# A transformer layer on eight cores: squares folded by VectorE, and weight loads that wait for a transposing transfer

**Profile.** How to read it: one execution, slowest core, us unless ns; L and a number is a source line. 1 busy time by engine, 2 the same in 40 slices (tenths; PEclk the granted TensorE clock), 3 DMA queues, 4 the chain that set the end, 5 groups by cost and what they waited for, 6 DMA issues and landing times.

```text
span 1196.6 us, 18145 instructions; the slowest of 8 cores (1180.8 to 1196.6 us)
## 1 busy us (share of the span) xinstructions
PE 1165.3 (97%) x6617; PEld 579.5 (48%) x6617; DVE 517.9 (43%) x911; ACT 403.8 (34%) x553; POOL 188.6 (16%) x217
## 2 busy tenths in 40 slices
PE   6999999999999899999799999999999999999997
PEld 4566666665544344444344444444444444444444
DVE  3422332244455643366535356642667331331326
ACT  3311011133365422557023365323472123102114
POOL 0010000000002331034200014321143000000000
PEclk8999999999999999999899999999999999999999
DMA  8599333443546538656455566466556354664644
GB/s 175 108 173 192 75 54 71 85 76 67 85 78 98 88 63 138 109 89 86 63 91 98 88 97 88 87 110 115 80 94 107 54 86 71 110 120 80 117 97 141
DMA packets 55205, 116.81 MB, mean 98 GB/s; under 512 B 21152, under 2 KB 27728, under 8 KB 55120
## 3 DMA queue, kind: packets, MB, share of 16 engines
q0 software_dynamic: 23648, 90.58, 46.3%
q1 hardware_dynamic: 30272, 24.51, 8.9%
q10 hardware_dynamic: 1200, 0.56, 0.2%
HBM read 193.60 MB, written 8.41 MB: 169 GB/s over the span
## 4 chain that ended last, share of the span: by engine, by line
PE 89%; DMA 5%; DVE 3%; issue 1%; ACT 1%; POOL 0%; SPq 0%; DVEq 0%; ACTq 0%; POOLq 0%
PE psf L704 24%; PE psf L708 24%; PE psf L728 24%; PE ps_m L910 5%; DMA pc_sb<-pn_sb 3%; PE ps_m L831 2%; PE ps_m L854 2%; PE ps_m L843 2%; DVE hm_sb L1086 1%; DMA x_sb<-xT 1%; PE ps_m L765 1%; PE ps_m L816 1%; PE ps_m L870 1%; PE ps_m L885 1%; DMA rs_sb<-row 1%
## 5 line engine op out<-in xcount | busy, mean ns | idle before, releaser
L704 PE MATMUL psf<-h_sb,wf_sb 128*128 128x512 bf16 (+1 forms) x1464 | 324.4, 364 | 0.0
L708 PE MATMUL psf<-h_sb,wf_sb 128*128 128x512 bf16 (+1 forms) x1464 | 324.1, 364 | 0.0
L728 PE MATMUL psf<-a_sb,wf_sb 128*128 128x512 bf16 (+2 forms) x1606 | 315.6, 355 | 0.0
L1107 DVE TENSOR_TENSOR a_sb<-silu_sb,psf 128x512 bf16<-128x512 bf16 (+1 forms) x198 | 127.2, 642 | 408.9 <-PE psf L708 304.9
L996 ACT ACTIVATE silu_sb<-psf 128x512 bf16<-128x512 f32 (+1 forms) x198 | 110.9, 561 | 390.6 <-PE psf L704 383.2
L728 PEld LDWEIGHTS psf<-a_sb,wf_sb 128*128 128x128 bf16 x1606 | 153.5, 98 | 150.4 <-issue 6.7
L708 PEld LDWEIGHTS psf<-h_sb,wf_sb 128*128 128x128 bf16 x1464 | 143.3, 98 | 151.0
L704 PEld LDWEIGHTS psf<-h_sb,wf_sb 128*128 128x128 bf16 x1464 | 140.2, 98 | 145.7 <-issue 3.4
L1116 DVE SCALAR_TENSOR_TENSOR x_sb<-psf,x_sb 128x512 f32<-128x512 f32 (+2 forms) x152 | 91.2, 605 | 151.3 <-PE psf L728 151.0
L591 POOL DMA_DIRECT2D wf_sb<-wup x84 | 45.4, 540 | 487.8 <-PE psf L708 312.8
L996 ACT ACT_TABLE_LOAD x44 | 56.5, 1283 | 70.0 <-PE psf L704 69.6
(11 more groups left out here) (106 smaller groups left out, 786.8 us busy)
## 6 DMA issues: line engine op xcount, KB each, us to landing
wf_sb<-wup POOLq DMA_DIRECT2D x84, 512.0 KB, 5.8
wf_sb<-wdn POOLq DMA_DIRECT2D x31, 704.0 KB, 8.0
wm_sb<-win POOLq DMA_DIRECT2D x24, 512.0 KB, 7.1
wm_sb<-wout POOLq DMA_DIRECT2D x16, 512.0 KB, 5.8
outT<-x_sb SPq DMA_DIRECT2D x24, 256.0 KB, 3.6
x_sb<-xT SPq DMA_DIRECT2D x2, 2048.0 KB, 20.6
x_sb<-xT SPq DMA_DIRECT2D x8, 384.0 KB, 12.2
rs_sb<-row SPq DMA_DIRECT2D x12, 256.0 KB, 3.5
```

The costliest lines, as they stand in the source:

```text
L704: m = pe.h.matmul(pg[:, 0:n], w[:, 0, d, :], h_sb[:, d, c0:c0 + n], start=d == 0, stop=d == 7)
L708: m = pe.h.matmul(pu[:, 0:n], w[:, 1, d, :], h_sb[:, d, c0:c0 + n], start=d == 0, stop=d == 7)
L728: m = pe.h.matmul(po[:, 0:n], w[:, l, k * 128:(k + 1) * 128], a_sb[:, l, c0:c0 + n], start=l == 0, stop=l == 10)
L1107: dve.h.tensor_tensor(a_sb[:, lf % 11, c0:c0 + n], silu_sb[:, g % 2, 0:n], BANK["up", g][:, 0:n], ALU.mult).then_inc(d_a, 1)
```

**Starting point.**

| what | before |
|---|---|
| time, median of 3 runs | 1201.3 us (1200.98 to 1314.66) |
| the profiled execution, its own time | 1198.47 us |
| its span, on the slowest core (core 5) | 1196.6 us |
| spans of the eight cores | 1180.8 to 1196.6 us |
| TensorE busy | 1165.3 us, 97% |
| VectorE busy | 517.9 us, 43% |
| ScalarE busy | 403.8 us, 34% |
| GpSimd busy | 188.6 us, 16% |
| chain that ended last | TensorE 89%, DMA 5%, VectorE 3% |
| of it, the transposing transfers (pc_sb<-pn_sb) | 3% |

**Computes.**

```python
x = x + 0.5 * swiglu(rmsnorm(x, ffn1_norm_g), ...)
h = rmsnorm(x, mix_norm_g)
q, k, v, zg = jnp.split(h @ w_in + b_in, ...)
y_attn = sliding_window_sink_attention(q, k, v, sinks)   # blocks of 128 queries, 256 keys, 8 heads of 64
y_gmlp = chunked_spatial_gating(gelu(zg), ...)           # chunks of 128
y = concat([rmsnorm(y_attn, attn_out_norm_g), rmsnorm(y_gmlp, gmlp_out_norm_g)])   # 512 + 512 features
x = x + (y @ w_out + b_out)
x = x + 0.5 * swiglu(rmsnorm(x, ffn2_norm_g), ...)
return rmsnorm(x, final_norm_g)
```

**Change tried.** GpSimd's division moves from the slot of N to a step D of its own, one slot later in nearly all blocks. From the first division on, GpSimd waits before each weight load until all transposing transfers of the divisions that it has made have landed. VectorE adds the four squares of each half in two steps (step fold), one slot after the squares; the sums over features become one matmul of 256 columns in place of eight of 128, one slot later, and the scaling follows a slot later in most blocks.

```diff
-LAG = {"S": 0, "C1": 1, "X": 4, "N": 4, "gm": 6, "T": 6, "M": 8, "PV": 10, "sq": 10, "st": 11, "ap": 12}
+LAG = {"S": 0, "C1": 1, "X": 4, "N": 4, "D": 5, "gm": 6, "T": 6, "M": 8, "PV": 10, "sq": 10, "fold": 11, "st": 12,
+       "ap": 13}
 BLOCKS = {
-    0: [LAG, LAG, LAG | {"M": 9, "PV": 11, "sq": 13, "st": 14, "ap": 15},
-        LAG | {"X": 5, "N": 5, "gm": 6, "T": 8, "M": 10, "PV": 12, "sq": 14, "st": 15, "ap": 16}],
-    1: [LAG, LAG, LAG, LAG | {"M": 8, "PV": 10, "sq": 12, "st": 13, "ap": 14}],
+    0: [LAG, LAG, LAG | {"M": 9, "PV": 11, "sq": 12, "fold": 13, "st": 14, "ap": 15},
+        LAG | {"X": 5, "N": 5, "gm": 6, "T": 8, "M": 10, "PV": 12, "sq": 13, "fold": 14, "st": 15, "ap": 16}],
+    1: [LAG, LAG, LAG, LAG | {"M": 9, "PV": 11, "sq": 11, "fold": 12, "st": 13, "ap": 14}],
 }
...
+        slots[at["D"]][0:0] = [("D", n)]
+        slots[at["fold"]][0:0] = [("fold", n)]
...
-        do = {"N": divided, "ap": ap}
+        do = {"D": divided, "ap": ap}
...
+        divisions = 0
         for i, step in enumerate(ORDER):
             if step[0] in do:
                 do[step[0]](step)
+                divisions += step[0] == "D"
             while later and later[0][0] == i:
                 _, _, u, after = later.pop(0)
+                if divisions:
+                    pool.wait_ge(t_in, 16 * divisions)
                 for s in after:
                     pool.wait_ge(DONE_BY[s[0]], PER_STEP.get(s[0], 1) * NO[s])
                 load(u)
...
             if key[0] == "y":
-                for half in range(2):
-                    s = SQ_SLOT[key, half]
-                    pe.wait_ge(*SQ_DONE[key, half])
-                    for r in range(4):
-                        m = pe.h.matmul(pq[:, half * 128:half * 128 + 128], ones_sb[:, :],
-                                        sq_sb[:, s, r * 128:(r + 1) * 128], start=r == 0, stop=r == 3)
+                s = SQ_SLOT[key, 0]
+                pe.wait_ge(d_f1, key[1] + 1)
+                m = pe.h.matmul(pq[:, 0:256].rearrange("p (a t) -> p a t", a=2), ones_sb[:, :],
+                                sq_sb[:, s:s + 2, 0:128], start=True, stop=True)
                 last = True
...
+        def fold(step):
+            n = step[1]
+            s = SQ_SLOT[("y", n), 0]
+            assert SQ_SLOT[("y", n), 1] == s + 1
+            dve.wait_ge(*SQ_DONE[("y", n), 1])
+            dve.h.tensor_tensor(sq_sb[:, s:s + 2, 0:256], sq_sb[:, s:s + 2, 0:256], sq_sb[:, s:s + 2, 256:512],
+                                ALU.add).then_inc(d_f2, 1)
+            dve.wait_ge(d_f2, n + 1)
+            dve.h.tensor_tensor(sq_sb[:, s:s + 2, 0:128], sq_sb[:, s:s + 2, 0:128], sq_sb[:, s:s + 2, 128:256],
+                                ALU.add).then_inc(d_f1, 1)
```

More of the change, by code:

```diff
@@ L330, in build_program @@
     d_yg, d_wo, d_far, d_sq, d_sk = [semaphore(n) for n in ("d_yg", "d_wo", "d_far", "d_sq", "d_sk")]
+    d_f2, d_f1 = [semaphore(n) for n in ("d_f2", "d_f1")]
     g_pn, g_yg, g_ap = [semaphore(n) for n in ("g_pn", "g_yg", "g_ap")]
@@ L1221, in program_dve @@
         do = {"sq": sq, "ap": ap, "up": up, "dn": dn, "bp": bp, "v": v, "z": z, "ln": ln, "C": shifted, "N": summed,
-              "M": masked, "gm": gm, "wo": wo}
+              "M": masked, "gm": gm, "fold": fold, "wo": wo}
         dve.h.memset(brow_sb[:, :], 0.0).then_inc(d_con, 1)
```

**Outcome.** New time over old: 1.0131, so slower.

The changed kernel takes 1216.4 us (median of 4 runs, 1215.21 to 1217.51) where the kernel before takes 1201.14 (the three runs above and one more); the ratio of the fast runs is 1.0131, with a 95% interval of 1.0114 to 1.0149. It is 1.3% slower, and the prediction was 1183.

A forecast was written before the change was run, and what follows sets the result against it. The prediction took TensorE, busy for 97% of the span, to bound the kernel. From 1201.3 us it took 13 for held loads and 5.4 for fewer matmuls, giving 1183 us, range 1174 to 1199.

The forecast's parts named there:

- nothing on the path: VectorE's adding of squares, about 0.5 us a block, some 8 us in all, claimed to cost the span nothing.
- The held loads: GpSimd's weight loads kept back until transfers land: TensorE's waits for masked probabilities go, 13 us saved.
- The danger that the prediction named: Weights land after TensorE wants them, 2 us lost per block, about 1228 us; slower by over 2% given 0.05.
- One sum for eight: TensorE's sums of squares: one matmul of about 0.11 us replaces eight taking 0.45, saving 5.4 us over 16 blocks.

**Why the prediction of 1183 us was wrong.**

The prediction said that TensorE bounds the kernel, that holding weight loads during the transposing transfers would give back 13 us, that one sum in place of eight matmuls in each of 16 blocks would give 5.4 us, and that VectorE would pay for adding the squares (the fold) off the path, "with a slot of slack ahead of the sums: nothing on the path". The time went to 1216.4 us instead, from 1201.1.

**The held loads: right.** With them alone the kernel took 1183.6 us. The transfers landed in at most 6.3 us, where one had taken 17.8 before, and the 11.8 us of waits for masked probabilities went. The 13 us can't be checked to the microsecond: the kernel before took 1201.1 us in the runs of the result and 1195.1 to 1196.0 in later runs, beside which the held loads with the late sums put back (the first two of every four blocks, or the first with no fold anywhere) came to 1184.1 and 1183.5 us, about 12 less. The slowest cores gained most; the median core gained 7.6 us (1189.2 to 1181.6, on one chip). A transfer with a weight load beside it took 17.8 us, against 3.1 at best. The Trainium skill says in "Trainium Kernel Development and Optimization", Key Constraints, that transfers issued by SyncE, ScalarE and GpSimd run on the same 16 DMA engines and interleave, and these two times agree with it. The danger that the prediction named, weights coming late behind the held loads, did not come: in the changed kernel TensorE waited 1.1 us for feed-forward weights and 0.3 for the mixer's on the slowest core.

**One sum for eight: right in size, and small.** In the chain of the changed kernel such a matmul holds TensorE for 0.11 us:

```profile
443.34 0.11 PE ps_m L752
```

With the first two of every four blocks put back, so with a fold in eight blocks, TensorE was busy for 1158.8 us on core 0; with only the first put back and no fold anywhere it was 1161.0. That is 2.2 us less, of the 2.7 that 0.34 us a block gives. The times of these two kernels, 1184.1 and 1183.5 us, don't tell them apart.

**"Nothing on the path": this step failed.** It counted VectorE's time (0.71 us a block, 0.42 and 0.29, where 0.5 was predicted) and a slot of slack, but not what the sums meet in their new slot, nor what stands ahead of the fold in VectorE's order. Three things were overlooked, and one follows from the other:

- The sums come a slot later in ten of the sixteen blocks. The sum of the first of every four blocks then falls into the slot of the fourth block's scores, which hold all four PSUM banks of the mixer. TensorE waits 3.0 us for a bank, 4 times, 12.2 us. With the slots and the held loads but no fold these 12.2 us were there, and the kernel took 1201.4 us in place of 1183.6.
- The scaling comes a slot later in the same blocks, and on GpSimd it now stands behind another block's division. VectorE's gating two blocks on needs the buffer that the scaling reads, and waits 30.9 us in 8 times.
- The fold stands behind that gating on VectorE, and TensorE behind the fold: 14.6 us in 6 times. With the later slots but no fold the gating waited 32.9 us and TensorE none of it.

So the main cause is the later slot of the sums and of the scaling, in the first two of every four blocks, and the fold makes TensorE feel the second half of it. With the first of every four blocks put back to its earlier slot and eight matmuls, the median core went from 1212.6 to 1190.8 us; with the first two put back, to 1179.2 us, although eight blocks kept the fold and its slots. With the first of every four put back, the kernel took 1195 us with a fold in the other twelve blocks and 1183.5 with none, though VectorE's gating waited 20.1 us in both. The median cores of different chips may be compared here: those of the kernel before took 1189.3, 1189.2 and 1187.3 us in three sets of runs.

The sum closes from rows. Against the held loads alone, the changed kernel has 26.8 - 1.1 = 25.7 us more of waits at the sums, and about 5.4 us less of sums. Its slowest core had a mean granted clock of 0.986, against 0.996: an estimate of 0.010 x 1213 = 12 us. That makes 25.7 - 5.4 + 12 = 32 us, and 1216.4 - 1183.6 = 33 were measured. The traces bear out the last two terms together: TensorE was busy for 1167.6 us on that core, against 1161.8 on the slowest undisturbed core traced with the held loads alone, so 5.8 us more where 12 - 5.4 gives 6.6. The prediction had no term for the clock behind new waits.

A smaller part is the fold's place by itself. With only the first of every four blocks put back, two waits of 1.79 and 1.83 us for the second block's fold had no late scaling ahead of them: VectorE had worked for some 12 us without a pause, and the fold stood last. What stays open is what a fold in all sixteen blocks would cost with the scaling in time, as that was not run.

**What to carry to other kernels.**

A step that moves by a slot has new neighbours: look at who holds its bank there, at what now stands ahead of it on each engine, and at who writes the buffer that it releases. VectorE was busy for 43% of the span and had time to spare, but no slack: it went through its steps in the order of the list, so the fold came as late as the latest wait ahead of it, up to 6.0 us for GpSimd's scaling. Run the halves of a two-part change apart: here one gave about 8 us on the median core and 12 or more on the slowest, and the other took some 30.

**What the runs showed of the hardware.**

The same wait does not always cost the same clock. In the changed kernel TensorE waited 3.04 us for a bank four times on core 7. Here is TensorE's timeline behind two of them:

```profile
542.77 0.37 PE L752 MATMUL ps_m<-sq_sb,ones_sb 128*128 128x256 bf16 x1 [3.04 <-DVE p_sb L1184]
542.94 3.13 PE L712 MATMUL psf<-h_sb,wf_sb 128*128 128x512 bf16 x8
...
731.66 0.27 PE L752 MATMUL ps_m<-sq_sb,ones_sb 128*128 128x256 bf16 x1 [3.04 <-DVE p_sb L1184]
731.78 1.89 PE L712 MATMUL psf<-h_sb,wf_sb 128*128 128x512 bf16 x8
```

The eight matmuls behind the one take 3.13 us, and behind the other 1.89. The granted clock was 0.50 from 542.94 to 544.50 us, the lower level, and 1.00 from 731.78 to 733.50. Two of the four waits were followed by the lower level and two by the full one. Waits of 3.0 to 3.4 us thus cost between their own length and some 1 to 2 us more here: behind the one of 3.38 us that ended at 405.39, 22 matmuls took 6.59 us, where 22 of the same shape had taken 4.92 at full clock from 397.09 on.
